# A product on POOL in place of the second exponential of a gated linear recurrence

### Which function is being tuned?

```python
u = causal_depthwise_conv(u_lru, conv_w[l], conv_b[l])
r = sigmoid(einsum(u, w_r) + b_r)              # block-diagonal
i = sigmoid(einsum(u, w_i) + b_i)
log_a = -LRU_C * r * softplus(-lam)
a = exp(log_a)
mult = sqrt(max(-expm1(2.0 * log_a), 0.0))     # sqrt(1 - a*a)
h = scan(h = a * h + mult * (i * u))           # along positions
y_b = (h * silu(g_lru)) @ w_lru_proj[l]
...
merged = gates[:, :, 0] * y_a + gates[:, :, 1] * y_b
out = merged @ w_out[l] + b_out[l]
x = layer_norm(DEEPNORM_ALPHA * x + out, ln_gain[l], ln_bias[l])
```

### Which lines change?

The second exponential on ACT goes; POOL multiplies `As` with itself into `Ms`, tile by tile, when ACT has written `As`. The next tanh on ACT waits for its own `As` in place of `Ms`. The loads of the remaining recurrence weights are put between the products, each at the first product at which its buffer is known to be free; what follows them in POOL's program follows the 64 products.

```diff
                     act.wait_ge(s_gt, 2 * t + 1)
                     if t:
-                        act.wait_ge(s_M, t)
+                        act.wait_ge(s_A, t)
                     act.activation(out=thr[:], in_=pB[:, 0:512], func=AF.Tanh, bias=col2(D_HBR + ch), scale=0.5).then_inc(s_th, 1)
...
                     act.activation(out=As[hf][:, sl], in_=thr[:], func=AF.Exp, bias=col2(D_HSC + ch), scale=col2(D_HSC + ch)).then_inc(s_A, 1)
-                    act.activation(out=Ms[hf][:, sl], in_=thr[:], func=AF.Exp, bias=col2(D_SC1 + ch), scale=col2(D_SC1 + ch)).then_inc(s_M, 1)
...
             pool.dma_start(out=BDI, in_=bd_d[1]).then_inc(d_bd, 16)
-            for k in range(44, 56):
+            k = 44
+            for t in range(4 * NU):
+                hf, sl = UNITS[t // 4][1], slice(512 * (t % 4), 512 * (t % 4) + 512)
+                while k < 56 and (WDONE[k - NW][0] is s_pj or (WDONE[k - NW][0] is s_lp and t >= WDONE[k - NW][1])
+                                  or (WDONE[k - NW][0] is s_zp and t >= 2 * WDONE[k - NW][1] + 4)):
+                    load_w(k)
+                    k += 1
+                pool.wait_ge(s_A, t + 1)
+                pool.tensor_tensor(out=Ms[hf][:, sl], in0=As[hf][:, sl], in1=As[hf][:, sl], op=ALU.mult).then_inc(s_M, 1)
+            while k < 56:
                 load_w(k)
+                k += 1
 
 
             pool.wait_ge(s_lp, 60)
```

### What does the profiler show before the change?

One profiled execution on the slowest core, in us unless ns is written; L12 is line 12 of the kernel. 1 busy time (PEld: TensorE's weight loads), 2 busy tenths in 40 slices (PEclk: granted clock), 3 DMA queues, 4 the chain that ended last, 5 costly groups with the idle time before them and its releaser, 6 DMA issues.

```text
span 1515.6 us, 24534 instructions; the slowest of 8 cores (1499.2 to 1515.6 us)
## 1 busy us (share of the span) xinstructions
PE 1193.5 (79%) x7156; PEld 571.7 (38%) x7156; DVE 937.3 (62%) x1171; ACT 620.6 (41%) x1212; POOL 206.2 (14%) x243
## 2 busy tenths in 40 slices
PE   1687975898866879758887478888888869999992
PEld 0243442344342444424353333333333324444431
DVE  1346737564657357274655648888888843566676
ACT  1142433344232433424342358888888922111110
POOL 2212310331303114002321000000000220000001
PEclk9988987999987999879998799999999989999996
DMA  9911010100100010101100020000000791011122
GB/s 175 196 32 22 8 22 1 22 14 9 29 1 12 12 22 9 21 1 22 22 2 14 2 35 1 15 15 14 15 8 1 112 200 37 29 70 70 56 84 84
DMA packets 20720, 57.42 MB, mean 38 GB/s; under 512 B 2288, under 2 KB 2544, under 8 KB 19056
## 3 DMA queue, kind: packets, MB, share of 16 engines
q0 software_dynamic: 14832, 33.22, 13.7%
q1 hardware_dynamic: 5760, 22.62, 4.2%
HBM read 80.65 MB, written 8.39 MB: 59 GB/s over the span
## 4 chain that ended last, share of the span: by engine, by line
PE 56%; DVE 21%; issue 10%; DMA 6%; ACT 4%; POOL 1%; DVEq 1%; POOLq 0%; ACTq 0%; SPq 0%
PE pA L363 24%; DVE s_arena L752 4%; DVE s_arena L785 3%; DMA s_XT<-xT 3%; PE pS L446 3%; DVE s_arena L744 3%; PE pX L363 3%; PE pT L419 2%; PE pA L446 2%; DVE s_arena L763 2%; PE pB L378 2%; PE pY L579 2%; PE pS L579 2%; PE pS L447 2%; PE pA L447 2%
## 5 line engine op out<-in xcount | busy, mean ns | idle before, releaser
L363 PE MATMUL pA<-s_XT,s_wbf 128*128 128x512 bf16 (+1 forms) x2048 | 480.7, 385 | 89.0 <-ACT s_arena L614 51.5
L363 PEld LDWEIGHTS pA<-s_XT,s_wbf 128*128 128x128 bf16 x2048 | 198.3, 100 | 326.9 <-issue 119.3
L985 POOL TENSOR_TENSOR s_arena<-s_arena 128x512 f32<-128x512 bf16 (+1 forms) x120 | 137.2, 1144 | 606.8 <-ACT s_arena L626 501.3
L752 DVE TENSOR_TENSOR s_arena<-s_arena 64x512 bf16<-64x512 f32 (+1 forms) x168 | 187.2, 1114 | 29.1 <-DVE s_arena L744 25.0
L626 ACT ACTIVATE s_arena<-pA,s_cst 128x512 bf16<-128x512 f32 (+1 forms) x120 | 81.2, 677 | 188.2 <-PE pA L363 160.4
L643 ACT ACTIVATE s_arena<-pS 128x128 bf16<-128x128 f32 (+1 forms) x280 | 76.8, 316 | 136.0 <-PE pS L447 132.1
L363 PE MATMUL pA<-s_XT 128*128 128x512 bf16 x512 | 119.4, 388 | 5.9 <-ACT s_arena L684 5.9
L744 DVE TENSOR_TENSOR s_arena<-pB,s_arena 128x512 f32<-128x512 f32 (+1 forms) x120 | 81.4, 679 | 45.5 <-PE pB L378 26.8
L763 DVE COPY s_arena<-pT 128x512 bf16<-128x512 bf16 (+1 forms) x72 | 29.8, 414 | 119.3 <-PE pT L419 119.3
L693 ACT ACTIVATE s_wbf<-pA,s_cst 128x512 f32<-128x512 f32 x32 | 22.0, 688 | 165.8 <-PE pA L363 165.8
L620 ACT ACTIVATE s_arena<-pA,s_cst 128x512 bf16<-128x512 f32 (+1 forms) x72 | 47.8, 669 | 101.4 <-PE pA L363 101.4
(11 more groups left out here) (140 smaller groups left out, 1939.9 us busy)
## 6 DMA issues: line engine op xcount, KB each, us to landing
s_wbf<-win POOLq DMA_DIRECT2D x56, 256.0 KB, 3.9
s_XT<-xT POOLq DMA_DIRECT2D x8, 1024.0 KB, 45.9
s_arena<-xres SPq DMA_DIRECT2D x16, 512.0 KB, 3.3
y<-s_arena SPq DMA_DIRECT2D x16, 512.0 KB, 2.6
s_arena<-tab SPq DMA_DIRECT2D x4, 1024.0 KB, 13.5
s_XT<-win POOLq DMA_DIRECT2D x16, 256.0 KB, 14.4
s_arena<-wlp POOLq DMA_DIRECT2D x8, 256.0 KB, 14.6
s_arena<-wo POOLq DMA_DIRECT2D x8, 256.0 KB, 22.1
```

The costliest lines, as they stand in the source:

```text
L363: ins = pe.matmul(dst, lhsT=w[:, 128 * kc:128 * kc + 128], rhs=mov(kc), start=(kc == 0), stop=(kc == 7))
L752: dve.tensor_tensor(out=dst, in0=srcview(t1[rope % 2][lo:hi, 0:cols], d), in1=srcview(t2[lo:hi, 0:cols], d), op=ALU.add).then_inc(s_rope, 1)
L985: pool.tensor_tensor(out=t1[rope % 2][:, 0:cols], in0=kn[rope % 2][:, 0:cols], in1=ctab, op=ALU.mult).then_inc(s_t1, 1)
```

### How fast was the old version?

| | before |
|---|---|
| median of 3 runs | 1514.31 us (1513.66 to 1514.9) |
| the profiled execution's own time | 1517.15 us |
| its span on the slowest core | 1515.6 us |
| busy PE, DVE, ACT, POOL in the span | 1193.5, 937.3, 620.6, 206.2 us |
| granted TensorE clock, mean of the slowest core | 0.923 |
| POOL's tile products in the attention stage (line 985), mean | 1144 ns |

### Did it help?

Slower: a run takes 4.0% more time than it did.

| | before, same session | changed |
|---|---|---|
| median | 1514.61 us | 1575.74 us (1573.46 to 1580.21) |
| ratio to before, 95% interval | | 1.0402 (1.0371 to 1.0434) |
| profiled execution, its span | 1517.15, 1515.6 us | 1580.21, 1578.2 us |
| granted clock, mean of the slowest core | 0.923 | 0.898 |

A forecast was written before the change was run, and what follows sets the result against it. DVE and PE were taken to pace the recurrence and PE to fill the merge stage, so late loads are not regained. 1514.3 + 33 (loads) + 3 (recurrence) gave about 1550 us, range 1529 to 1572 us.

The forecast's parts named there:

- The loads: Before the merge stage: sixteen gate-weight loads start about 31 us later, ahead of twelve others in one queue; 33 us on the path.
- The 10 us that the prediction allowed either way: Load queue: residual and constant loads beside it could add some 10 us; faster draining when full could take off as much.
- The recurrence: Recurrence stage: 3 us slower on balance, from the later root, ACT catching up sooner, and POOL sharing memory with DVE.
- POOL's sharing of memory with DVE: Recurrence stage: counted within the 3 us slower on balance, with no size of its own.
- The later square root: Recurrence stage, ACT: root waits for POOL's last product, starting half a microsecond later in about half of the 16 units.
- the shorter ACT: Recurrence stage: ACT loses 59 exponentials of 0.81 us in the stretch shown, little on the path; it catches up sooner after roots.

### Why was the prediction half right, and what it missed?

**The measured outcome has two causes of about equal size.** The merge stage started 62.6 us later (1236.1 to 1298.7 us) and then took as long as before, 279.5 us. About 28 us came from a slower recurrence, because POOL's product reads SBUF, the memory of the tiles, while DVE's operations with two SBUF inputs want to read it too; about 33 us came from sixteen weight loads that now stand behind 64 products in POOL's program.

**The loads: right in mechanism and size.** The prediction let them start 31 us later, in front of the twelve weights that the merge stage needs, and put the 28 loads at 2.14 us each, 33 us on the path. In the changed kernel the 28 loads took 60.2 us, 2.15 each; they started 60.4 us later than before, since the slower recurrence came on top. With the loads held back in the kernel before, and nothing else changed, they started 29.7 us later, the merge stage 32.2 us later, and the kernel took 1550.0 us in place of about 1515. With the loads put back to their old time in the changed kernel it took 1546.5 in place of 1575.7 us. The 10 us that the prediction allowed either way, for other loads beside this queue or for a faster queue, did not show: 2.15 us for each load against 2.14.

**The recurrence: this step failed.** The prediction took the stage as 3 us slower "on balance", POOL's sharing of memory with DVE included. It measured 28: the 64th scan came 28.9 us later, on a stage that began 1.1 us later. The term that failed is that sharing, put at next to nothing without a row. It is in the DVE rows: with the same instructions DVE was 34.4 us busier, 0.54 us for each of the 64 products, all of it in four of the five lines with two SBUF inputs (the scan 1276 to 1420 ns, the product behind it 672 to 940); the fifth had nearly always started before the product that it met. DVE, which in the middle of this stage had been busy 70.9 of 80 us, absorbed little of that: some four fifths of it reached the end.

The trace of before could have sized it. In its attention stage POOL's products (line 985) run beside a DVE line with two SBUF inputs (752). From the timelines of DVE and POOL, 268 to 277 us:

```profile
269.40 1.48 DVE L752 TENSOR_TENSOR s_arena<-s_arena 128x512 bf16<-128x512 f32 x1 [0.24 <-DVE s_arena L744]
...
275.80 0.69 DVE L752 TENSOR_TENSOR s_arena<-s_arena 128x512 bf16<-128x512 f32 x1 [0.24 <-DVE s_arena L744]
```

```profile
269.17 1.16 POOL L985 TENSOR_TENSOR s_arena<-s_arena 128x512 f32<-128x512 bf16 x1 [0.56 <-ACT s_arena L626]
```

The DVE operation took 1.48 us when it started 0.23 us behind a product, and 0.69 with no product beside it. At 0.79 us for each meeting in which DVE comes second, 64 products cost up to 51 us as an estimate from these rows, and 25 if DVE is second in half of them. The 3 us of the prediction lay far below either.

The run that had POOL make the same product into a tile that nothing reads, with both exponentials still on ACT, took 1544.2 us with the loads at their old time; so the cost is not in waiting for the result. The run that had POOL fill that tile instead, reading nothing, took 1517.2 us, 1.0006 of before (0.9992 to 1.0020); so it is not in POOL being busy or writing either. From the first scan to the last, the recurrence took 319.6 us before, 346.8 in the changed kernel, 343.3 with the product into the unread tile and 319.2 with the fill.

The Trainium skill, page SBUF — State Buffer, section Who interferes with whom, says that a VectorE instruction with two SBUF inputs contends with a GpSimd instruction that reads SBUF and not with one that only writes it, and that the later of the two is blocked until the first is done. The trace agrees: 1.53 us in place of 0.67 beside a product, 0.67 beside a fill. The price is in the attention rows above.

**The later square root and the shorter ACT: nothing that shows.** The prediction gave the root's later start half a microsecond in half of the 16 units, some 4 us, and the shorter ACT some of it back. ACT did wait for POOL before its square roots, 16.9 us in all, but the DVE line behind the root was idle 14.0 us, 14.6 before. And ACT's 43.7 us less work turned into waiting: in front of the first tanh of a tile it waited 133.9 us for PE, 80.5 before. With the second exponential on ACT and the root not waiting for POOL the kernel took 1544.2, without that exponential 1546.5 us, the product on POOL and the loads early in both; so the two effects together are small, though each by itself was not measured.

**The sum** was 1550 us, the range ended at 1572 and the time was 1575.7. The direction held; the range failed because the one term that the prediction did not price from rows was nine times its size: with 28 in place of 3 the sum is 1575 us.

### What carries over to other kernels?

Work moved to an idle engine is not free if it reads the memory through which the pacing engine reads: before moving an operation to POOL, list the DVE operations with two SBUF inputs that run at that moment, and price each meeting at the time one has to sit out the other; a stage in which the two engines already meet has the price in its rows. DVE operations that read PSUM were not stretched by POOL's products here (0.80 us for one that began inside a product, as without), and POOL's fills, which only write, stretched none. And look at what stands behind the moved work in the new engine's program: loads issued by that engine now wait for it, and a burst of them that used to be over before the next stage's weights can become the queue in front of them.

### What did the runs show of the hardware that was not expected?

The collision works both ways and goes by who starts first: a POOL product of 1.04 us took 1.87 when a scan had started 0.18 us ahead of it, and a scan of 1.28 took 1.87 when it started inside a product. It does not depend on type: the bf16 gate operations (684 to 870 ns) are stretched like the f32 ones. And two SBUF inputs are not the whole list: a copy of 128x3 bf16, with one, took 0.53 us when it began inside a product (at 893.80 us), 0.15 to 0.16 otherwise.

TensorE's granted clock was a little lower in the slower recurrence. Between 1035 and 1115 us, before and then after:

```profile
1035.00:1115.00 80.00, 69.55 (x314) 29.60 (x313) 70.94 (x106) 66.77 (x88) 1.06 (x2) 1.00 0.07 11
```

```profile
1035.00:1115.00 80.00, 62.62 (x272) 26.11 (x272) 72.69 (x97) 51.70 (x66) 21.70 (x18) 0.98 0.08 14
```

PE, which waits for DVE's tiles, was busy 62.62 in place of 69.55 us, and the mean granted clock was 0.98 in place of 1.00, the upper level of 2.4 GHz; in other words a little of the stretch ran at the lower level, 1.2 GHz. With the product into the unread tile the clock was 0.98 there too, with the fill 1.00. What that adds to the 28 us of the recurrence was not separated from what DVE's stretched operations cost directly.
